# The router product of an output-projection stage turned round: weights stationary in four column groups, partial sums folded by one product

## The diff under test

The router product is turned round. Each k-step now has the 128x32 block of router weights stationary and 128 tokens moving, and its output goes to the 32 PSUM partitions `q*32..q*32+31` with q = k mod 4, so that each of four column groups of the array sums four k-steps. ScalarE copies the four partial sums (128 partitions x 128 tokens) to SBUF, and one product with a constant matrix `fold` (ones where the partition is e, e+32, e+64 or e+96 for expert e) adds them and brings tokens back to the partitions. On TensorE that product stands after part 7, one part behind the router product. For the last tile both stand after the loop. GpSimd makes `fold` at the start of the stage.

```diff
+            pool.memset(fold[:], 0.0).then_inc(fold_made, 1)
+            for q in range(4):
+                pool.wait_ge(fold_made, q+1)
+                pool.affine_select(out=fold[:], in_=fold[:], compare_op=ALU.not_equal, fill=1.0, base=-NE*q,
+                        pattern=[[-1, NE]], channel_multiplier=1).then_inc(fold_made, 1)
...
                 for k in range(KD):
-                    m=nc.tensor.matmul(ps[:, LB, 0:NE], hT[:, k], rw[:, k], start=(k==0), stop=(k==KD-1))
-                m.then_inc(logits_ready, 1)
+                    q=k%4
+                    m=nc.tensor.matmul(ps[q*NE:(q+1)*NE, LB, 0:128], rw[:, k], hT[:, k], start=(k<4),
+                            stop=(k>=KD-4))
+                m.then_inc(parts_ready, 1)
+            def fold_logits(t):
+                pe.wait_ge(parts_copied, t+1)
+                nc.tensor.matmul(ps[:, LB, 256:256+NE], parts[:], fold[:], start=True, stop=True).then_inc(
+                        logits_ready, 1)
...
-                    if e==6 and first: pe.wait_ge(rw_loaded, 16)
+                    if e==6 and first:
+                        pe.wait_ge(rw_loaded, 16)
+                        pe.wait_ge(fold_made, 5)
                     if e==6 and not first: router(t-1)
+                    if e==7 and not first: fold_logits(t-1)
...
             for i in range(4): h_turn(TT-1, 1, i)
             router(TT-1)
+            fold_logits(TT-1)
...
             def logits_copy(t):
+                act.wait_ge(parts_ready, t+1)
+                nc.scalar.copy(parts[:], ps[:, LB, 0:128]).then_inc(parts_copied, 1)
                 act.wait_ge(logits_ready, t+2)
                 nc.scalar.copy(logits[:, bass.ds(t, 1), :].rearrange("p o e -> p (o e)"),
-                        ps[:, LB, 0:NE]).then_inc(logits_copied, 1)
+                        ps[:, LB, 256:256+NE]).then_inc(logits_copied, 1)
```

More of the change, by code:

```diff
@@ L1433, in out_projection @@
         ident=sb("ident", [128, 128])
+        parts=sb("logit_parts", [128, 128])
+        fold=sb("fold", [128, NE])
         ss=sb("ss", [128, 2])
@@ L1457, in out_projection @@
         hT_copied=sem("hT_copied")
+        parts_ready=sem("logit_parts_ready")
+        parts_copied=sem("logit_parts_copied")
+        fold_made=sem("fold_made")
         logits_ready=sem("logits_ready")
```

## What the kernel has to compute

```python
D_MODEL, SEQ, N_EXPERTS = 2048, 2048, 32
y = jnp.concatenate([att, hm], axis=-1) @ w_out[l]           # (2048 tokens, 2048)
x = x + g1 * y
h2 = rmsnorm(x, ffn_norm_g[l]) * (1 + sc2) + sh2
x = x + g2 * grouped_moe(h2, router_w, router_b, w_gate_up[l], w_down[l])
...
def grouped_moe(h, router_w, ...):
    xt = h.reshape(T, D)                                      # (2048, 2048), float32
    aff = jax.nn.sigmoid((xt @ router_w).astype(jnp.float32)) # (2048, 32)
    # top-1 group of 8 experts, then top-2 experts in it, SwiGLU experts
```

## Where the time went without the edit

| what | value |
|---|---|
| median of 3 runs | 6776.06 us (6760.39 to 6777.32) |
| profiled execution: its own time | 6756.77 us |
| its span, from first to last instruction | 6755.0 us |
| PE (TensorE matmul) busy in the span | 6048.8 us, 90% |
| ACT (ScalarE) busy / DVE (VectorE) busy | 1192.5 us, 18% / 2642.7 us, 39% |
| mean granted TensorE clock | 0.943 |
| out_projection, main loop, 3700 to 4600 us: PE busy | 900 of 900 us, clock 0.99 |
| end of that stage, 4600 to 4660 us: PE busy | 20.5 of 60 us, clock 0.60 |

### Its profile

One profiled execution on the slowest core, in us unless ns is written; L12 is line 12 of the kernel. 1 busy time (PEld: TensorE's weight loads), 2 busy tenths in 40 slices (PEclk: granted clock), 3 DMA queues, 4 the chain that ended last, 5 costly groups with the idle time before them and its releaser, 6 DMA issues. The chain is left out here.

```text
span 6755.0 us, 73739 instructions
## 1 busy us (share of the span) xinstructions
PE 6048.8 (90%) x23443; PEld 3011.4 (45%) x23443; DVE 2642.7 (39%) x4493; ACT 1192.5 (18%) x2702; POOL 1079.3 (16%) x1004
## 2 busy tenths in 40 slices
PE   7995898999999989899687999993899999999993
PEld 2553454544554456656564554551333333333331
DVE  0302888998999934334462111112111111111112
ACT  0402111112111023323352111110011011011012
POOL 0000000000000089888500000002011111101100
PEclk9996898999999999999889999996899999999996
DMA  6513232333232322222154111110876666788667
GB/s 244 172 58 108 77 104 68 113 111 105 76 112 91 104 90 87 90 82 85 51 168 182 75 68 68 62 68 28 294 244 247 208 235 227 281 303 295 240 229 292
DMA packets 310544, 987.31 MB, mean 146 GB/s; under 512 B 31016, under 2 KB 132686, under 8 KB 259422
## 3 DMA queue, kind: packets, MB, share of 16 engines
q1 hardware_dynamic: 267696, 822.78, 33.5%
q0 software_dynamic: 38512, 155.44, 8.2%
q10 hardware_dynamic: 4160, 6.91, 0.3%
HBM read 824.87 MB, written 160.19 MB: 146 GB/s over the span
## 5 line engine op out<-in xcount | busy, mean ns | idle before, releaser
L997 PE MATMUL idx_ps<-idx_w_in_ring,idx_hT_tiles 128*128 128x440 f32 x3584 | 1325.5, 532 | 0.0
L1970 PE MATMUL ex_ps<-ex_w_gate_up,ex_xT 128*64 128x512 f32 x5248 | 1148.6, 595 | 8.8 <-DMA ex_w_gate_up<-in_w_gate_up_dram 6.5
L997 PEld LDWEIGHTS idx_ps<-idx_w_in_ring,idx_hT_tiles 128*128 128x128 f32 x3584 | 679.9, 190 | 637.9 <-issue 637.9
L1544 PE MATMUL op_ps<-op_w_out,op_yT 128*128 128x512 f32 x2048 | 905.0, 598 | 8.6 <-issue 7.1
L1970 PEld LDWEIGHTS ex_ps<-ex_w_gate_up,ex_xT 128*64 128x64 f32 x5248 | 372.3, 137 | 725.8 <-issue 714.1
L1074 DVE MAX8 idx_max<-idx_isc 128x8 f32<-128x384 f32 (+13 forms) x448 | 639.8, 1428 | 67.6 <-DVE idx_isc L1066 4.4
L1077 DVE MATCH_REPLACE8 idx_isc<-idx_max,idx_isc 128x384 f32<-128x384 f32 (+13 forms) x448 | 631.8, 1410 | 2.1 <-issue 0.3
L1544 PEld LDWEIGHTS op_ps<-op_w_out,op_yT 128*128 128x128 f32 x2048 | 385.1, 192 | 459.9 <-issue 458.2
L1986 PE MATMUL ex_ps<-ex_w_down,ex_actT 128*64 128x512 f32 x2624 | 584.4, 598 | 3.2 <-issue 3.2
L2041 DVE TENSOR_TENSOR ex_gate_sig<-ex_ps,ex_sigmoid 128x256 f32<-128x256 f32 x82 | 34.8, 425 | 1081.9 <-ACT ex_sigmoid L2011 1081.9
L1185 POOL TENSOR_SCALAR att_ada_w_ring<-att_ada_w_ring,silu_c 128x512 f32<-128x512 f32 x256 | 398.2, 1564 | 40.2 <-DMA att_ada_w_ring<-in_ada_w_dram 35.9
(11 more groups left out here) (301 smaller groups left out, 5280.6 us busy)
## 6 DMA issues: line engine op xcount, KB each, us to landing
ex_w_gate_up<-in_w_gate_up_dram SPq DMA_DIRECT2D x256, 1024.0 KB, 14.7
ex_w_down<-in_w_down_dram SPq DMA_DIRECT2D x128, 1024.0 KB, 6.7
idx_hT_tiles<-h_tiles SPq DMA_DIRECT2D x114, 1024.0 KB, 5.2
att_ada_w_ring<-in_ada_w_dram POOLq DMA_DIRECT2D x128, 512.0 KB, 4.1
mod_ada_w_ring<-in_ada_w_dram SPq DMA_DIRECT2D x8, 4096.0 KB, 24.6
idx_w_in_ring<-in_w_in_dram SPq DMA_DIRECT2D x7, 3520.0 KB, 14.3
z<-idx_z_stage SPq DMA_DIRECT2D x112, 220.0 KB, 5.2
in_w_in_ring<-in_x_dram SPq DMA_DIRECT2D x16, 1024.0 KB, 7.8
```

Of the source, the lines that this page charges most:

```text
L997: t=nc.tensor.matmul(ps[:, Z_BANK+j, 0:ZN2], hT[:, j, k], wz[:, cb%2, k], start=(k==0), stop=(k==KD-1))
L1544: m=nc.tensor.matmul(ps[:, n], yT[:, j, k], w[:, k, n*512:(n+1)*512], start=(k==0), stop=(k==KD-1))
L1970: m=nc.tensor.matmul(ps[g*64:(g+1)*64, GU].rearrange("p (u c) -> p u c", u=2), xT[:, j, k, h*64:(h+1)*64], w[:, :, g], start=(k==0), stop= ...
```

## Expected

PE (TensorE) was taken to bound the stage. 1.8 us less in each of 15 tiles, 27 us, plus 2.4 us in the last tile made 29 us less, from 6772 to 6743 us, range 6722 to 6765.

## Measured

Change in run time: -0.7%.

| what | value |
|---|---|
| after, median of 4 runs | 6716.07 us (6709.49 to 6727.82) |
| before, median of 4 runs | 6768.23 us (6758.18 to 6777.32) |
| ratio after / before | 0.993, 95% interval 0.9907 to 0.9954 |
| profiled execution of after: its own time, its span | 6727.82 us, 6725.8 us |
| the stage, before (3594.33 to 4630.16 us) | 1035.8 us |

"The stage" runs from the product that turns the parameter rows (the first of out_projection on PE) to the end of the last logits copy. It is 43.0 us shorter. What comes behind it took 2124.84 us before (6755.0 - 4630.16) and 2124.85 after (6725.8 - 4600.95). What comes ahead of it took 3594.3 and 3608.1 us, though its code is the same.

What follows compares the result with a forecast made beforehand.

Steps and rivals of the forecast that it cites:

- the clock: Granted clock in the loop: the prediction had no term for it falling behind the router product, so no time was counted.
- the cost of a record: Router product in the loop: each of 32 records about 0.04 us with four groups, 1.3 us a tile.
- the last tile: Exposed router product at half rate: 7.03 us becomes about 3.4; copy, fold and handovers give back about 1.2; net 2.4.
- TensorE bounds the stage: Whole stage: records follow without a gap, so what leaves PE's queue leaves the time; 3.49 us a tile was the router product.
- Turning the product round wins nothing by itself: Router product: 128 moving columns take 0.107 us a record against 0.109 before; the gain hangs on groups running side by side.
- the best case that was named: Router product in the loop: four groups at their best give 0.027 us a record, 0.86 us a tile.
- 0.2 us for the change of grouping and 0.22 for the fold: Each tile: 0.2 us for filling and draining, an estimate, and 0.22 us for the fold's two records at the old rate.
- The ways to miss: Router product: no overlap, 6783 us (slower: chance 0.04); or only two records at a time, 2.1 us a tile, gain 22 us.
- the level of 6772: Whole kernel before: the middle level in us from which the gain was subtracted, its runs spread over 17 us.

## Review

### Why the prediction was right in its direction and too small

The change made the kernel faster, 6768.23 to 6716.07 us (ratio 0.993, 0.9907 to 0.9954). The main cause is that the records of four column groups run side by side on TensorE: the router product of a tile holds it for 1.01 us and not 3.49. That is 32 of the 43 us by which the stage shrank, and the same product of the last tile gives 4 more; the other 7 are a fall of the granted clock that the old product caused and the new one doesn't. The forecast was 29 us less, 6743 us, in a range of 6722 to 6765; the measured median lies 6 us below that range. The steps that failed are a term put at nothing, the clock (6.8 us), and two terms sized too small, the cost of a record (most of 5 us over 15 tiles) and the last tile (1.7 us).

- **TensorE bounds the stage, what leaves its queue leaves the time.** Right. It is busy for all of the loop before and after (890 of 890 and 870 of 870 us), so the fold never waited for its copy there, and the step between two router products fell from 62.01 to 59.87 us; nothing was given back behind the stage, which took 2124.84 and 2124.85 us to the end of the kernel.
- **Turning the product round wins nothing by itself; the gain hangs on groups that overlap.** Right. With all sixteen k-steps in one column group the product took 3.61 us, with two groups 1.87, with four 1.01. In each group a record starts every 0.109 us, as long as 128 moving columns take, whatever the others do. With the groups used one after another, four k-steps each, it took 2.39 us and the kernel 0.9968 of the time before (0.9955 to 0.9982): there, too, by the spacing of the starts, a record of the next group started ahead of three that still waited. The Trainium skill, "TensorE: Matmul & The Clock Gate", in "The mechanism" of its part on row and column tiling, says that matmuls start and end in program order and that only weight loads are pulled ahead. The starts of this case differ: read in program order they would put records of one group 6 ns apart, while one group alone never has them closer than 109 ns. The measured starts are followed here; on the order of the ends the trace says nothing, as it models them.
- **A record costs about 0.04 us, 1.3 us a tile, as loads and matmuls must be issued.** This is the first step that failed, by size. The records go at 0.032 us, 1.01 us a tile. Starts of different groups lie 7 ns apart, so issue sets nothing here: four records start every 0.109 us, which is the 0.027 us a record of the best case that was named (0.86 us a tile), and the other 0.15 us lie at the ends of the product.
- **0.2 us for the change of grouping and 0.22 for the fold.** Near: the `w_out` records ahead of the narrow groups take 0.09 us longer than ahead of a turning product, those behind the groups 0.10 (0.09 behind the old product too), the fold takes 0.14 us and the records behind it 0.08 more. The Trainium skill, "TensorEngine Tiling (Array Packing)", in "Key Properties", has it that a change of the tiling mode drains the engine. The 0.09 us on the way into the narrow groups agree with it; on the way back no more than 0.01 us shows. Together a tile now adds 1.4 us to a step, where 1.7 were forecast, and the old product added 3.58 with what it cost behind it, where 3.49 were reckoned: 2.14 us saved in each of 15 tiles, 32.1 us and not 27.
- **The last tile gives 2.4 us.** Too little, by the same step. Its product, at half the clock, went from 7.03 to 1.94 us, not 3.4. (That 3.4 is the loop's 1.7 at half the rate, which has the fold in it, and the fold stands in the 1.2 again.) The added copy, fold and handovers cost 1.0 us (1.2 in the forecast). Product to last copy went from 7.26 to 3.19 us, 4.1 us less.
- **What wasn't in the sum: the clock.** This is the second step that failed: the sum reckons the loop at one rate before and after. Before, the granted clock fell to its lower level right behind the old router product in four of fourteen steps, at 1.70 us each, 6.8 us; the loop's mean was 0.99, which the profile before showed and which was passed over. After, it stays at 1.00. The cause is the old product in one piece, 3.49 us of records with 32 moving columns for each block of 128 stationary ones. With the old product cut in two halves, seven microseconds apart, the clock stayed up and the stage took 1027.4 us, 1035.8 before. With a product as long (3.61 us), but 128 columns moving in each record, it stayed up as well. With the old product added to the changed kernel it fell again, in eleven of fourteen steps, at the earliest 2.9 us after the old product's first record. Whether the few moving columns or the wide stationary blocks do it no run separates, and what picks the steps is open; each of these three variants was profiled once.
- **The ways to miss.** With records that don't overlap the forecast gave 6783 us; its own terms, 6 to 8 us on 6772, make 6778 to 6780. It didn't come to that; the run nearest to it, with one group alone, made the stage 4.5 us longer than before (1040.3 and 1035.8 us), and that with the clock never falling.
- **The rest.** The medians lie 52 us apart and the stages 43. The code ahead of the stage and behind it is the same, yet in seven profiled executions of this kernel and its variants it took 3593 to 3612 us ahead and 2118 to 2134 us behind. The other 9 us are within that and within the interval (31 to 63 us); no part of the change was found in them. From the median before, 6768.23 us, the 43 us of the stage alone lead to 6725 us, inside the range. So of the 27 us between 6743 and 6716.07, 14 are the steps named above, 4 the level of 6772 from which the forecast was counted, and 9 stay open.

### What to carry to other kernels

A product with few moving columns and full 128-column blocks stationary can cost as much as if its weight loads set the pace: here 32 moving columns took 0.109 us a record, as long as 128 do, with TensorE's weight loads busy for all of the product (3.50 of 3.50 us). Turned round it gains nothing in one column group, but with its k-steps spread in rotation over four groups of 32 it ran in 29% of the old product's time here, and the fold of the partial sums cost one short product a tile. Fold over all 128 partitions: over 64 or 32 the fold and the change around it cost 0.29 us more. Count the groups: the time went as one over their number, 3.61, 1.87 and 1.01 us. Where a loop that is always busy shows a mean granted clock below 1.00, compare the lengths of equal steps: a few long ones lead to the stretch that makes the clock fall, and cutting that stretch in two can be enough.

### What the runs showed of the hardware

- TensorE started float32 matmul records of four column groups 7 ns apart, and those of one group 109 ns apart, for 128 moving columns.
- Read by the spacing of the starts, it started a record of another group while three records of the group ahead still waited: 466 ns after the first where eight of 109 ns were queued.
- The granted clock fell with the engine at 100% busy in the profile. The old product held it for 3.49 us and the one with a single group for 3.61; only the old one, with 32 moving columns a record, made the clock fall, and in two pieces of 1.7 us it did not. The falls began 2.9 to 4.1 us after its first record.
- The change from 128-column to 32-column groups cost 0.09 us at full clock. A product over 32 or 64 contracted rows between two over 128 took 0.33 us to the next start, where one over 128 rows took 0.14.
